# The first output projection in pairs of tiles, seven products of half size for eight

## The chip, the cores and the metric

The kernel runs on one core of one Trainium2 chip, as one program. The time is the device time of an execution in microseconds (us). An engine is written PE (TensorE's matmuls), PEld (its weight loads), DVE (VectorE), ACT (ScalarE), POOL (GpSimd) or SP (the engine whose queue issues most transfers). "The trace" is one profiled execution of the kernel before.

## The reference, cut to what matters

Two transformer blocks run one after the other on 1024 tokens of width 1024, all in float32: attention, convolution and memory attention, then a gated feed-forward net, and in the second block a mixture of 32 experts. The change lies in the first block, in the product of `mixed` with `w_out`:

```
def first_block(x, mem, positions, ...):
    h = x
    ...
    attn = ...        # (1, 1024, 512)
    c = ...           # (1, 1024, 256), the convolution's part
    mo = ...          # (1, 1024, 256), the memory's part
    mixed = jnp.concatenate([attn, c, mo], axis=-1)
    h = h + mixed @ w_out[l]
    f = rms_norm(h, ffn_norm_g[l]) @ w_up[l]
    f = depthwise_conv(f, ffn_dw_w[l], ffn_dw_b[l])
    fg, fu = jnp.split(f, 2, axis=-1)
    h = h + (jax.nn.silu(fg) * fu) @ w_down[l]
```

Everything after `h` (the first block's feed-forward net and the whole second block) needs this product.

## The kernel before

Activations lie feature by feature: a tile is 128 features (partitions) by T = 1024 tokens, and KD = 8 tiles make the width of 1024. The big buffer `big` (called `hidden` in `mid`) has KF = 22 such tiles. When `mid` begins, tiles 4 to 7 hold the attention's output, 12 and 13 the memory's, 14 and 15 the convolution's; the others hold queries, keys and values that nobody reads any more.

`mid` is one phase of the program. An all-engine barrier stands ahead of it and behind it. Each engine has its own list of instructions there, written out by hand, and semaphores tie the lists together. It does three things in a row.

1. **Projection.** For each of the n_po = 8 output tiles j, PE multiplies the weights `wp[:, j % 4]` (a ring of four tiles of 512 KB in the buffer `po_w`) with the eight tiles of `mixed`, once for each half of the tokens (BANK = 512, as much as one PSUM bank takes). These are 16 matmul calls of 128x512 for a tile (line 1201), 128 in all. A float32 call shows as two instructions in the trace. Four slots of two PSUM banks take turns.
2. **Sum and norm.** DVE adds the tile to `h` (line 1304), multiplies it with the norm's gain into `n[k]` (line 1306), and sums the squares (line 1298) that ACT makes (line 1261). `add_square(k)` stands for that sum, and the semaphore `sum_added` counts it. PE sums the eighth sum over partitions in 16 small instructions (line 1209, `token_sums`). Between the halves of the first up projection tile (line 1231) it does `token_sums` and `spread`.
3. **Up projection.** Tile pairs of `w_up` follow in 21 rounds of seven products of four calls each (line 1251). This is one level of Strassen's scheme already, with sums of weight quarters (lines 1329 to 1332) and of token halves (lines 1316 to 1319) on DVE, and products kept one by one (line 1340; the first of a round by ACT, line 1273).

SP's queue loads the first `w_up` tile, then weight tiles 4 to 7 of the projection (line 1178; each waits until PE is done with the tile four before it), then stores the eight tiles of `h` (line 1181), then loads the other `w_up` tiles. The order that matters in the projection is this:

```
for j in range(n_po):
    pe.wait_ge(wp_ready[j % 4], 16 * (j // 4 + 1))
    begin(("po", j))
    for a in (0, BANK):
        for k in range(KD):
            mm = nc.tensor.matmul(slot(("po", j))[:, a:a + BANK], wp[:, j % 4, k, :], mixed[k][:, a:a + BANK], ...)
    mm.then_inc(done, 1)
```

Of the kernel before, what the change touches and what calls it, by code (L numbers as in the profile page):

```python
# [12 lines left out]
ALU = mybir.AluOpType  # L13
# [75 lines left out]
def cols(ap):  # L89
    return [ap[:, k, :] for k in range(ap.shape[1])]  # L90
# [998 lines left out]
                norm("km", 1)  # L1089


def mid(nc, din, vecs, cst, h, mixed, hidden, po, V, w_down, down_ready, x_back, h_dram, h_back):

# [12 lines left out]
    with Phase(nc, tag) as ph:  # L1106
# [7 lines left out]
        wp, wp_ready = po.w, po.ready  # L1114
        ph.sems += wp_ready
        flat = wp[:].rearrange("p r k n -> p (r k n)")
        raw = flat[:, 0:2 * T].rearrange("p (s t) -> p s t", s=2)
        y = flat[:, 2 * T:4 * T].rearrange("p (s t) -> p s t", s=2)
        diag = flat[:, 0:T].rearrange("p (t n) -> p t n", t=TT)
# [10 lines left out]
        done, dve_kept, act_kept, scaled, squared, sum_added, tok_ready, tok_inverted, rstd_ready, step = (ph.sem(s) for s in (  # L1130
            "done", "dve_kept", "act_kept", "scaled", "squared", "sum_added", "tok_ready", "tok_inverted", "rstd_ready", "step"))
        middle, conved, silu_done, hid_done = (ph.sem(s) for s in ("middle", "conved", "silu_done", "hid_done"))
        h_stored, tsum_ready, wsum_ready, p1_kept, product_kept, raw_ready = (ph.sem(s) for s in (
            "h_stored", "tsum_ready", "wsum_ready", "p1_kept", "product_kept", "raw_ready"))

# [7 lines left out]
        def slot(x):  # L1143
            return ring[:, pos[x] % 4, :]

        def product_done(i, j):
            return n_po + 2 + 7 * (i - 1) + j + 1

        def bank(i, j):
            return banks[:, (7 * (i - 1) + j) % 8, :]  # L1150
# [12 lines left out]
        with nc.Block() as block:  # L1163
            @block.sync
            def _(sp):
                def load_up(i):
                    if i == 1:

                        sp.wait_ge(sum_added, KD)
                    if i >= 2:  # L1170

                        sp.wait_ge(hid_done, i - 1)
                    sp.dma_start(up[:, i % 2], din["w_up"][i]).then_inc(up_ready[i % 2], 16)

                load_up(0)
                for j in range(4, n_po):
                    sp.wait_ge(done, j - 3)
# [12 lines left out]
            @block.tensor  # L1190
            def _(pe):
                def begin(x):
                    if pos[x] >= 4:
                        wait_kept(pe, pos[x] - 4)

                for j in range(n_po):
                    pe.wait_ge(wp_ready[j % 4], 16 * (j // 4 + 1))
                    begin(("po", j))
                    for a in (0, BANK):
                        for k in range(KD):  # L1200
                            mm = nc.tensor.matmul(slot(("po", j))[:, a:a + BANK], wp[:, j % 4, k, :], mixed[k][:, a:a + BANK],  # L1201
                                                  start=(k == 0), stop=(k == KD - 1))
                    mm.then_inc(done, 1)

                def token_sums():
                    begin(("tok",))
                    pe.wait_ge(sum_added, KD)
                    for t in range(TT):
                        mm = nc.tensor.matmul(slot(("tok",))[:, t:t + 1], ssum[:, t * P:(t + 1) * P], cst["ones"][:, 0:1],
                                              start=True, stop=True)  # L1210
                    mm.then_inc(tok_ready, 1)

                def spread():
                    begin(("rstd",))
                    pe.wait_ge(tok_inverted, 1)
                    for a in (0, BANK):
                        mm = nc.tensor.matmul(slot(("rstd",))[:, a:a + BANK], cst["ones"],
                                              diag.rearrange("p t n -> p (t n)")[:, a:a + BANK], start=True, stop=True)
                    mm.then_inc(rstd_ready, 1)

                pe.wait_ge(up_ready[0], 16)
                for s in range(2):
                    x = ("f", 0, s)
                    begin(x)
                    for a in (0, BANK):
                        if a:
                            (token_sums, spread)[s]()
                        for k in range(KD):
                            if (s, a) == (0, 0):
                                pe.wait_ge(scaled, k + 1)  # L1230
                            mm = nc.tensor.matmul(slot(x)[:, a:a + BANK], up[:, 0, (2 * k + s) * P:(2 * k + s + 1) * P],
                                                  n[k][:, a:a + BANK], start=(k == 0), stop=(k == KD - 1))
                    mm.then_inc(done, 1)

                for i in range(1, n_up):
                    pe.wait_ge(up_ready[i % 2], 16 * (i // 2 + 1))
                    s1, s2, s3, s4 = wsum[i % 2]
                    products = [(quarter(i, 0, 0), B[0][0]), (quarter(i, 0, 1), B[1][0]), (s2, tsum[1]), (s3, tsum[2]),
                                (s1, tsum[0]), (s4, B[1][1]), (quarter(i, 1, 1), tsum[3])]
                    for j, (wj, bj) in enumerate(products):  # L1240
                        q = 7 * (i - 1) + j
                        if q >= 8:
                            wait_product_kept(pe, *divmod(q - 8 + 7, 7))
                        elif q % 2 == 0:
                            wait_kept(pe, 8 + q // 2)
                        if j == 2:
                            pe.wait_ge(wsum_ready, i)
                            if i == 1:
                                pe.wait_ge(tsum_ready, 1)
                        for k in range(4):  # L1250
                            mm = nc.tensor.matmul(bank(i, j), wj[:, k, :], bj[:, k, :], start=(k == 0), stop=(k == 3))  # L1251
# [37 lines left out]
            def _(dve):  # L1289
# [3 lines left out]
                def add_square(k):  # L1293
# [8 lines left out]
                for k in range(n_po):  # L1302
                    dve.wait_ge(done, k + 1)
                    V_.tensor_tensor(h[:, k, :], slot(("po", k)), h[:, k, :], ALU.add).then_inc(dve_kept, 1)
                    dve.wait_ge(dve_kept, k + 1)
                    V_.tensor_scalar(n[k], h[:, k, :], vecs["ffn_g"][:, k:k + 1], None, ALU.mult).then_inc(scaled, 1)
                    if k:
                        add_square(k - 1)
# [50 lines left out]
                for i in range(n_up):  # L1359
# [2 lines left out]
                        assemble(i)  # L1362
                    for s in range(2):
                        if i == 0:
                            dve.wait_ge(done, n_po + s + 1)
# [1828 lines left out]
def program(nc, din, out, upto=99):  # L3194
    small, tables = constants()
    with ExitStack() as ctx:
# [21 lines left out]
        with ExitStack() as stack:  # L3218
# [27 lines left out]
            with ExitStack() as short:  # L3246
# [4 lines left out]
                mixed = cols(proj[:, 4:8, :]) + cols(conv) + cols(proj[:, 12:14, :])  # L3251
                mid(nc, din, vecs, cst, h, mixed, big, w_po, V, V[:, 0:KF * P], down_ready, x_back, h_dram, h_back)
# [28 lines left out]
def lay_out(x):  # L3281
# [8 lines left out]
    def wrows(w):  # L3290
# [17 lines left out]
         "w_out": wtiles(x["w_out"][0]), "w_down": wtiles(x["w_down"][0])}  # L3308
# [63 lines left out]
```

## Time and profile before

| | |
|---|---|
| median of 3 runs | 3159.12 us (3155.45 to 3160.69) |
| the profiled execution | 3164.65 us: a span of 3162.6 us, and 2.05 us around it |
| PE busy in the span | 2974.3 us (94%) |
| DVE, ACT, POOL busy | 1453.0 us (46%), 882.1 us (28%), 89.7 us (3%) |
| mean granted clock of TensorE | 0.971 of 2.4 GHz |

The busy share of PE is a mean over many stages. What a change in one stage is worth has to be read in that stage: from PE's timeline there, from what PE waited for, and from what follows. The granted clock is given as a share of full speed: 1.00 is the 2.4 GHz level, 0.50 the 1.2 GHz level. Matmuls are pipelined, so an instruction's own duration (592 ns) is longer than the distance from one start to the next, and it is this distance that counts in a stream.

### The profile page before, as it was taken

What the parts mean: (1) busy time and instruction counts of PE and PEld (TensorE: products, weight loads), DVE (VectorE), ACT (ScalarE), POOL (GpSimd) and SP (SyncE); (2) the same over time, 40 slices, a digit from 0 to 9 for tenths busy, and PEclk for the clock granted to TensorE, in tenths of its full rate; (3) what the DMA queues carried; (4) which work ended last, traced back from release to release, by engine and by line L of the source; (5) the groups of instructions that cost most, each with busy time, mean ns of one, the idle gap of its engine ahead of it and who ended that gap; (6) DMA issues with size and microseconds to landing.
All of it is one profiled execution on the core that took longest, in us unless ns stands there. A gap on an engine that the chain in (4) does not pass through costs nothing. (4 is left out here: it accounts for less than half of the span.)

```text
span 3162.6 us, 42500 instructions
## 1 busy us (share of the span) xinstructions
PE 2974.3 (94%) x17632; PEld 1719.7 (54%) x17632; DVE 1453.0 (46%) x1915; ACT 882.1 (28%) x1594; POOL 89.7 (3%) x106
## 2 busy tenths in 40 slices
PE   8999899999999998999999998987889799999996
PEld 4434444444444443444454445554455499999994
DVE  7834676146666664444553007757664501111113
ACT  2111676111111113344200116645531221212121
POOL 0000000000000000000000000003000000000002
PEclk9999999999999999999999999988989899999998
DMA  3112901111111114332231000010200399999994
GB/s 128 50 47 40 291 1 81 67 40 49 45 40 40 54 40 183 145 139 112 87 80 60 27 0 1 1 43 13 84 16 10 132 389 401 403 399 402 399 390 170
DMA packets 110766, 403.03 MB, mean 127 GB/s; under 512 B 8800, under 2 KB 21600, under 8 KB 105792
## 3 DMA queue, kind: packets, MB, share of 16 engines
q1 hardware_dynamic: 90832, 367.57, 31.2%
q0 software_dynamic: 6000, 21.37, 2.1%
q10 hardware_dynamic: 13824, 12.59, 1.2%
q8 instruction: 74, 1.21, 0.2%
q14 instruction: 36, 0.29, 0.0%
HBM read 364.79 MB, written 51.38 MB: 132 GB/s over the span
## 5 line engine op out<-in xcount | busy, mean ns | idle before, releaser
L2827 PE MATMUL ex_up_ps<-big,ex_xT 128*32 128x384 f32 x3072 | 345.3, 490 | 16.9 <-DMA big<-in_w_eup 7.5
L2829 PE MATMUL ex_up_ps<-big,ex_xT 128*32 128x128 f32 x3072 | 349.5, 274 | 0.0
L2829 PEld LDWEIGHTS ex_up_ps<-big,ex_xT 128*32 128x32 f32 x3072 | 331.9, 110 | 0.5
L1584 PE MATMUL dn_acc<-big,V 128*128 128x512 f32 x704 | 304.3, 595 | 1.6 <-PEq L43 1.6
L1584 PEld LDWEIGHTS dn_acc<-big,V 128*128 128x128 f32 x704 | 134.3, 191 | 169.9 <-issue 169.9
L1251 PE MATMUL fm_ring<-h,V 128*128 128x512 f32 x504 | 219.7, 592 | 0.0
L678 PE MATMUL f_acc<-h,f_w 128*128 128x512 f32 x416 | 184.1, 603 | 0.0
L470 DVE TENSOR_SCALAR_CACHE_REDUCE h<-ad_s_ps 128x1280 f32<-128x1280 f32 x64 | 92.9, 1488 | 190.7 <-PE ad_s_ps L350 190.7
L2829 PE MATMUL ex_y_ps<-ex_wd,ex_hT 128*32 128x128 f32 x1536 | 174.6, 274 | 0.0
L2827 PE MATMUL ex_y_ps<-ex_wd,ex_hT 128*32 128x384 f32 x1536 | 172.5, 490 | 0.8 <-DVE ex_hT L2962 0.8
L2829 PEld LDWEIGHTS ex_y_ps<-ex_wd,ex_hT 128*32 128x32 f32 x1536 | 168.7, 111 | 0.4
L1251 PEld LDWEIGHTS fm_ring<-h,V 128*128 128x128 f32 x504 | 95.8, 190 | 120.5 <-issue 120.5
L1282 ACT ACTIVATE po_w<-po_w,fm_up 128x1024 f32<-128x1024 f32 x44 | 54.3, 1233 | 342.8 <-DVE po_w L1355 340.7
L2827 PEld LDWEIGHTS ex_up_ps<-big,ex_xT 128*32 128x32 f32 x3072 | 127.5, 110 | 28.3 <-issue 21.4
L678 PEld LDWEIGHTS f_acc<-h,f_w 128*128 128x128 f32 x416 | 79.7, 193 | 101.8 <-issue 101.7
L2918 ACT ACTIVATE big<-ex_up_ps 128x384 f32<-128x384 f32 x32 | 15.7, 490 | 420.1 <-PE ex_up_ps L2829 420.1
L1201 PE MATMUL fm_ring<-big,po_w 128*128 128x512 f32 x256 | 110.1, 592 | 1.4 <-PEq L43 1.4
L2970 DVE TENSOR_TENSOR big<-big,ex_up_ps 128x384 f32<-128x384 f32 x32 | 17.7, 554 | 196.7 <-PE ex_up_ps L2829 196.7
L1685 ACT ACTIVATE dn_prod<-dn_prod 128x1024 f32<-128x1024 f32 x96 | 100.7, 1049 | 18.8 <-DVE dn_prod L1791 18.5
L468 DVE CUSTOM_DVE_ANT_0 a_prob<-a_s_ps,dil 128x1024 f32<-128x1024 f32 x64 | 75.8, 1222 | 61.7 <-PE a_s_ps L350 61.7
L2976 DVE TENSOR_TENSOR big<-ex_y_ps,big 128x768 f32<-128x768 f32 x32 | 30.6, 957 | 154.2 <-PE ex_y_ps L2829 154.2
L2910 ACT ACTIVATE ex_xT<-ex_x_ps,mod,a 128x96 f32<-128x96 f32 x264 | 88.6, 441 | 46.3 <-PE ex_x_ps L2838 46.3
(504 smaller groups left out, 4743.8 us busy)
## 6 DMA issues: line engine op xcount, KB each, us to landing
big<-in_w_eup SPq DMA_DIRECT2D x32, 4096.0 KB, 23.0
ex_wd<-in_w_edown SPq DMA_DIRECT2D x32, 2048.0 KB, 22.8
fm_up<-in_w_up SPq DMA_DIRECT2D x22, 1028.0 KB, 4.8
y_dram<-in_cos SPq DMA_DIRECT2D x1, 21504.0 KB, 73.4
dn_tail<-in_w_mod SPq DMA_DIRECT2D x32, 512.0 KB, 7.0
V<-in_w_down SPq DMA_DIRECT2D x8, 1408.0 KB, 6.6
y_dram<-big ACTq DMA_DIRECT2D x32, 288.0 KB
dn_tail<-in_w_in SPq DMA_DIRECT2D x17, 512.0 KB, 4.4
```

The source lines that it names most:

```text
L468: ins = V.tensor_tensor_reduce(p, s, b, 1.0, 3.0e38, ALU.add, ALU.min, low)
L470: ins = V.tensor_scalar(p, s, 1.0 if diff is None else -SCALE, 3.0e38, ALU.mult, ALU.min, accum_out=low)
L678: mm = nc.tensor.matmul(acc[:, j % 2, a:a + width], w[:, j % R, k, :], src[:, k, a:a + width], start=(k == 0), stop=(k == KD - 1))
L1201: mm = nc.tensor.matmul(slot(("po", j))[:, a:a + BANK], wp[:, j % 4, k, :], mixed[k][:, a:a + BANK], start=(k == 0), stop=(k == KD - 1))
L1251: mm = nc.tensor.matmul(bank(i, j), wj[:, k, :], bj[:, k, :], start=(k == 0), stop=(k == 3))
L1282: nc.scalar.activation(y[:, s, :], raw[:, s, :], ACT.Identity, bias=taps[:, 4 * s + 3:4 * s + 4], scale=taps[:, 4 * s + 1:4 * s + 2]).then ...
L1584: mm = nc.tensor.matmul(o[:, x * BANK:(x + 1) * BANK], wd[j % 2][:, k * P:(k + 1) * P], hidden[:, k, x * BANK:(x + 1) * BANK], start=(k == ...
L1685: last = nc.scalar.activation(prod[:, m % 2, a, :], prod[:, m % 2, a, :], ACT.Copy, accum_out=mod[:, m:m + 1, a])
L2827: nc.tensor.matmul(o[32 * g:32 * g + 32, 0:W], rows(g), w[:, 0:W], start=first, stop=last)
L2829: mm = nc.tensor.matmul(o[BR:P, g * P:(g + 1) * P], rows(g), w[:, W:BANK], start=first and g == 0, stop=last and g == GR - 1)
L2910: ins = nc.scalar.activation(xT[:, u, k, :], x_ps[:, k, 0:BR], ACT.Identity, bias=shift[:, k:k + 1], scale=a2[:, k:k + 1])
L2976: nc.vector.tensor_tensor(y[:, u], y_ps[:, :, 0:W], r["gate5"], ALU.mult).then_inc(y_kept, 1)
```

## The change

The eight output tiles are taken two at a time, as four pairs m. Within a pair the 1024 input features are split into two halves of four tiles, the output tiles are the two halves of the other side, and the tokens are split into two halves of 512. That makes a 2x2 product of blocks, and it is done with seven products of four calls (28 calls) where the plain form takes eight (32 calls). For this:

- PE runs 112 calls, product by product, into eight PSUM banks in turn (`po_bank`).
- DVE makes, for each pair, four sums of weight quarters (`po_sums`, 128x512 each), and once four sums of token blocks (`po_T`, 128x2048 each). For each pair it puts the products together by eleven sums of 128x512 on half tiles of `h`, where one sum of 128x1024 for each tile stood.
- ACT copies the first product of each pair out of PSUM (`keep_first`), between its squares.
- The sums are kept in tiles of `hidden` that nobody reads any more (0 to 3, 8 to 11, 16 to 21). The convolution's and the memory's rows of `w_out` change places when the weights are packed on the host, so that the second half of `mixed` is one block, tiles 12 to 15.
- Loads of weight tiles 4 to 7 now wait until PE is done with all seven products of the pair two before.

```
-                for j in range(n_po):
...
+                for m in range(n_po // 2):
+                    for j in (2 * m, 2 * m + 1):
+                        pe.wait_ge(wp_ready[j % 4], 16 * (j // 4 + 1))
+                    s1, s2, s3, s4 = po_S[m % 2]
+                    products = [(po_quarter(m, 0, 0), po_B[0][0]), (s4, po_B[1][1]), (po_quarter(m, 0, 1), po_B[1][0]),
+                                (s1, po_T[0]), (s3, po_T[2]), (s2, po_T[1]), (po_quarter(m, 1, 1), po_T[3])]
+                    for j, (wj, bj) in enumerate(products):
+                        if m and j < 3 and (m, j) != (1, 0):
+                            pe.wait_ge(po_kept, 7 * (m - 1) + (0, 1, 6)[j])
+                        if m and j == 1:
+                            pe.wait_ge(po_first, m)
+                        if j == 1:
+                            pe.wait_ge(po_wsum, m + 1)
+                        if m == 0 and j >= 3:
+                            pe.wait_ge(po_tsum, (1, 2, 3, 4)[j - 3])
+                        for k in range(4):
+                            mm = nc.tensor.matmul(po_bank(m, j), wj[:, k, :], bj[:, k, :], start=(k == 0),
+                                                  stop=(k == 3))
+                        mm.then_inc(po_done, 1)
...
             def _(act):
+                def keep_first(m):
+                    act.wait_ge(po_done, 7 * m + 1)
+                    nc.scalar.activation(po_P[m % 2], po_bank(m, 0), ACT.Copy).then_inc(po_first, 1)
+                keep_first(0)
                 for k in range(KD):
+                    if k % 2 == 0 and k // 2 + 1 < n_po // 2:
+                        if k >= 2:
+                            act.wait_ge(dve_kept, k)
+                        keep_first(k // 2 + 1)
...
+                def po_sums(m):
+                    s1, s2, s3, s4 = po_S[m % 2]
+                    A = [[po_quarter(m, x, y) for y in range(2)] for x in range(2)]
+                    for j in (2 * m, 2 * m + 1):
+                        dve.wait_ge(wp_ready[j % 4], 16 * (j // 4 + 1))
+                    st.done(V_.tensor_tensor(s1, A[1][0], A[1][1], ALU.add))
+                    st.done(V_.tensor_tensor(s2, s1, A[0][0], ALU.subtract))
+                    V_.tensor_tensor(s3, A[0][0], A[1][0], ALU.subtract)
+                    V_.tensor_tensor(s4, A[0][1], s2, ALU.subtract).then_inc(po_wsum, 1)
+                po_sums(0)
+                for out_, in0, in1, n_ in ((po_T[0], po_B[0][1], po_B[0][0], 1), (po_T[2], po_B[1][1], po_B[0][1], 2),
+                                           (po_T[1], po_B[1][1], po_T[0], 3), (po_T[3], po_T[1], po_B[1][0], 4)):
+                    V_.tensor_tensor(out_, in0, in1, ALU.subtract).then_inc(po_tsum, 1)
+                    dve.wait_ge(po_tsum, n_)
...
+                    dve.wait_ge(po_first, m + 1)
+                    kept(V_.tensor_tensor(h11, h11, po_P[m % 2], ALU.add), 1)
+                    kept(V_.tensor_tensor(h11, of(2), h11, ALU.add), 2)
+                    if m + 1 < n_po // 2:
+                        po_sums(m + 1)
+                    kept(V_.tensor_tensor(u, of(5), po_P[m % 2], ALU.add), 3)
+                    kept(V_.tensor_tensor(v, of(4), u, ALU.add), 4)
+                    st.done(V_.tensor_tensor(u, of(3), u, ALU.add))
+                    st.done(V_.tensor_tensor(h22, h22, v, ALU.add))
+                    kept(V_.tensor_tensor(h22, of(3), h22, ALU.add), 5)
+                    st.done(V_.tensor_tensor(h12, h12, u, ALU.add))
+                    kept(V_.tensor_tensor(h12, of(1), h12, ALU.add), 6)
+                    dve.sem_inc(dve_kept, 1)
+                    V_.tensor_scalar(n[ca], h[:, ca, :], vecs["ffn_g"][:, ca:ca + 1], None, ALU.mult).then_inc(scaled, 1)
+                    st.done(V_.tensor_tensor(h21, h21, v, ALU.add))
+                    kept(V_.tensor_tensor(h21, h21, of(6), ALU.subtract), 7)
+                    dve.sem_inc(dve_kept, 1)
+                    V_.tensor_scalar(n[cb], h[:, cb, :], vecs["ffn_g"][:, cb:cb + 1], None, ALU.mult).then_inc(scaled, 1)
+                    if m:
+                        add_square(ca - 1)
+                    add_square(ca)
+                add_square(KD - 1)
```

In the fences below `big` is `hidden`, `fm_ring` is the PSUM, `po_w` the ring of weights.

On PE the whole projection before, and what follows it:

```order
L1201 MATMUL fm_ring<-big,po_w 128x512 x128
L1231 MATMUL fm_ring<-V,fm_up 128x512 x4
L1231 MATMUL fm_ring<-fm_n,fm_up 128x512 x4
L1209 MATMUL fm_ring<-pack,fm_ssum 128x1 x8
```

On PE its last pair now (a row with `po_w` has plain weights, one without has sums of them), and what follows:

```order
L1233 MATMUL fm_ring<-big,po_w 128x512 x8
L1233 MATMUL fm_ring<-big 128x512 x4
L1233 MATMUL fm_ring<-big,po_w 128x512 x4
L1233 MATMUL fm_ring<-big 128x512 x12
L1233 MATMUL fm_ring<-big,po_w 128x512 x4
L1263 MATMUL fm_ring<-V,fm_up 128x512 x4
L1263 MATMUL fm_ring<-fm_n,fm_up 128x512 x4
L1241 MATMUL fm_ring<-pack,fm_ssum 128x1 x8
```

One run of 128 calls has become four runs of 28 (the first row holds the last product of the pair before too); the up projection and the token sums behind it stand where they stood.

On DVE the last output tile before, up to the token's inversion:

```order
L1304 TENSOR_TENSOR h<-fm_ring,h 128x1024
L1306 TENSOR_SCALAR fm_n<-h,vec 128x1024
L1298 TENSOR_TENSOR fm_ssum<-fm_ssum,fm_up 128x1024 x2
L1311 RECIPROCAL fm_tok<-fm_tok 128x8
L1312 TENSOR_TENSOR po_w<-pack,fm_tok 128x1024
```

On DVE the last pair now, from the sum that needs its sixth product:

```order
L1377 TENSOR_TENSOR big<-fm_ring,big 128x512
L1378 TENSOR_TENSOR big<-fm_ring,big 128x512
L1379 TENSOR_TENSOR big<-fm_ring,big 128x512
L1380 TENSOR_TENSOR h<-h,big 128x512
L1381 TENSOR_TENSOR h<-fm_ring,h 128x512
L1382 TENSOR_TENSOR h<-h,big 128x512
L1383 TENSOR_TENSOR h<-fm_ring,h 128x512
L1385 TENSOR_SCALAR fm_n<-h,vec 128x1024
L1386 TENSOR_TENSOR h<-h,big 128x512
L1387 TENSOR_TENSOR h<-h,fm_ring 128x512
L1389 TENSOR_SCALAR fm_n<-h,vec 128x1024
L1340 TENSOR_TENSOR fm_ssum<-fm_ssum,fm_up 128x1024 x3
```

Where four operations stood between the projection's end and the last sum of squares, fourteen stand between the sixth product of the last pair and that sum.

## Rows read from the trace of the kernel before

**Rows 1.** The page's first part: busy time, share of the span, instructions.

```profile
PE 2974.3 (94%) x17632; PEld 1719.7 (54%) x17632; DVE 1453.0 (46%) x1915; ACT 882.1 (28%) x1594; POOL 89.7 (3%) x106
```

**Rows 2.** Stretches: length, busy times (instructions), PEclk, DMA share, GB/s.

```profile
563.60:673.60 110.00, 109.99 (x257) 48.78 (x258) 19.51 (x19) 7.40 (x7) 0.00 (x0) 1.00 0.17 62
760.00:1000.00 240.00, 240.00 (x561) 106.30 (x560) 160.18 (x181) 38.79 (x41) 0.00 (x0) 1.00 0.13 44
2600.00:3000.00 400.00, 389.52 (x6776) 376.82 (x6770) 46.63 (x68) 73.00 (x207) 25.77 (x46) 1.00 1.03 401
```

**Rows 3.** PE's timeline at the projection's two ends (start, length, instruction, idle before).

```profile
563.61 28.56 PE L1201 MATMUL fm_ring<-big,po_w 128*128 128x512 f32 x66 [1.44 <-PEq L43]
...
673.55 3.60 PE L1231 MATMUL fm_ring<-V,fm_up 128*128 128x512 f32 x8
676.99 3.60 PE L1231 MATMUL fm_ring<-fm_n,fm_up 128*128 128x512 f32 x8
680.42 1.84 PE L1209 MATMUL fm_ring<-pack,fm_ssum 128*128 128x1 f32 x16
```

**Rows 4.** DVE's timeline behind the projection's last matmul.

```profile
673.83 1.23 DVE L1304 TENSOR_TENSOR h<-fm_ring,h 128x1024 f32<-128x1024 f32 x1 [10.59 <-PE fm_ring L1201]
675.09 0.75 DVE L1306 TENSOR_SCALAR fm_n<-h,vec 128x1024 f32<-128x1024 f32 x1
675.76 2.48 DVE L1298 TENSOR_TENSOR fm_ssum<-fm_ssum,fm_up 128x1024 f32<-128x1024 f32 x2
```

**Rows 5.** DVE's timeline: a large sum, then the weight sums of a later round.

```profile
684.05 2.28 DVE L1316 TENSOR_TENSOR h<-V 128x2048 f32<-128x2048 f32 x1
...
915.68 0.69 DVE L1329 TENSOR_TENSOR V<-fm_up 128x512 f32<-128x512 f32 x1
916.41 0.69 DVE L1330 TENSOR_TENSOR V<-V,fm_up 128x512 f32<-128x512 f32 x1
917.13 0.69 DVE L1331 TENSOR_TENSOR V<-fm_up 128x512 f32<-128x512 f32 x1
917.74 0.68 DVE L1332 TENSOR_TENSOR V<-fm_up,V 128x512 f32<-128x512 f32 x1
918.34 0.68 DVE L1340 TENSOR_TENSOR po_w<-fm_ring,V 128x512 f32<-128x512 f32 x1
```

**Rows 6.** Groups by line: ACT's squares (count, busy us, mean ns, idle), and its kept products.

```profile
L1261 ACT ACTIVATE fm_up<-h 128x1024 f32<-128x1024 f32 x7 | 7.4, 1057 | 88.7 <-DVE h L1304 88.7
...
L1273 ACT ACTIVATE V<-fm_ring x21: 576/578/597, 708.2 to 1192.0; 128x512 f32<-128x512 f32 x21
```

**Rows 7.** DVE and PE behind the barrier of a later phase (timelines).

```profile
2255.47 0.69 DVE L2340 TENSOR_SCALAR big<-big 128x1024 f32<-128x1024 f32 x1 [0.73 <-PEq L43]
...
2255.47 1.96 PE L2131 MATMUL go_ps<-big 128*128 128x512 f32 x4 [1.47 <-PEq L43]
```

**Rows 8.** PE's timeline, and stretches behind small pauses (columns as in rows 2).

```profile
143.33 0.58 PE L711 MATMUL f_M<-pack,f_msum 128*128 128x1 f32 x4 [1.61 <-ACTq L839]
...
144.30:147.70 3.40, 3.40 (x6) 1.32 (x5) 3.33 (x3) 1.06 (x1) 0.00 (x0) 0.51 0.02 5
147.70:150.00 2.30, 2.30 (x7) 1.10 (x6) 2.23 (x3) 0.00 (x0) 0.00 (x0) 0.98 0.00 0
...
526.60:533.50 6.90, 6.18 (x26) 3.32 (x22) 5.39 (x28) 4.71 (x19) 0.00 (x0) 0.51 1.02 407
...
563.60:567.00 3.40, 3.39 (x8) 1.61 (x9) 0.00 (x0) 0.00 (x0) 0.00 (x0) 1.00 0.71 225
...
682.30:686.00 3.70, 3.70 (x9) 1.62 (x9) 3.30 (x3) 0.27 (x1) 0.00 (x0) 1.00 0.00 0
```

**Rows 9.** Transfers: KB each and us to landing; the experts' first load.

```profile
po_w<-in_w_out SPq DMA_DIRECT2D x8, 512.0 KB, 3.2
...
h<-in_x SPq DMA_DIRECT2D x1, 4096.0 KB, 16.6
...
2504.32 20.40 SPq L1977 DMA_DIRECT2D big<-in_w_eup  x2
```

More of the change, by code:

```diff
@@ L1089, in _, with mid @@
                 norm("km", 1)
-def mid(nc, din, vecs, cst, h, mixed, hidden, po, V, w_down, down_ready, x_back, h_dram, h_back):
+def mid(nc, din, vecs, cst, h, hidden, po, V, w_down, down_ready, x_back, h_dram, h_back):
     tag = "fm"
@@ L1116, in mid @@
         flat = wp[:].rearrange("p r k n -> p (r k n)")
+        mixed = [hidden[:, 4:8, :], hidden[:, 12:16, :]]
+        po_B = [[x[:, :, y * BANK:(y + 1) * BANK] for y in range(2)] for x in mixed]
+        po_T = [hidden[:, x:x + 2, :].rearrange("p a (b n) -> p (a b) n", b=2) for x in (8, 10, 16, 18)]
+        po_S = [[hidden[:, 2 * x + y // 2, y % 2 * BANK:(y % 2 + 1) * BANK].rearrange("p (k n) -> p k n", k=4) for y in range(4)]
+                for x in range(2)]
+        po_P = [hidden[:, 20, x * BANK:(x + 1) * BANK] for x in range(2)]
+        po_U = [hidden[:, 21, x * BANK:(x + 1) * BANK] for x in range(2)]
+        first_half, last_half = slice(0, BANK), slice(BANK, T)
         raw = flat[:, 0:2 * T].rearrange("p (s t) -> p s t", s=2)
@@ L1132, in mid @@
         middle, conved, silu_done, hid_done = (ph.sem(s) for s in ("middle", "conved", "silu_done", "hid_done"))
+        po_done, po_kept, po_tsum, po_wsum, po_first = (ph.sem(s) for s in ("po_done", "po_kept", "po_tsum", "po_wsum", "po_first"))
         h_stored, tsum_ready, wsum_ready, p1_kept, product_kept, raw_ready = (ph.sem(s) for s in (
@@ L1146, in product_done, with po_bank, po_quarter @@
         def product_done(i, j):
-            return n_po + 2 + 7 * (i - 1) + j + 1
+            return 2 + 7 * (i - 1) + j + 1
+        def po_bank(m, j):
+            return banks[:, (7 * m + j + 4) % 8, :]
+        def po_quarter(m, tile, half):
+            return wp[:, (2 * m + tile) % 4, 4 * half:4 * half + 4, :]
         def bank(i, j):
@@ L1176, in _ @@
                 for j in range(4, n_po):
-                    sp.wait_ge(done, j - 3)
+                    sp.wait_ge(po_done, 7 * (j // 2 - 1))
                     sp.dma_start(wp[:, j % 4], din["w_out"][j].rearrange("p (k n) -> p k n", k=KD)).then_inc(wp_ready[j % 4], 16)
@@ L1192, in begin @@
                 def begin(x):
-                    if pos[x] >= 4:
-                        wait_kept(pe, pos[x] - 4)
-                for j in range(n_po):
[L1197 to L1203, printed above, removed]
+                    if x == ("f", 0, 0):
+                        pe.wait_ge(po_kept, 7 * (n_po // 2 - 1) + 1)
+                        pe.wait_ge(po_first, n_po // 2)
+                    else:
+                        pe.wait_ge(dve_kept, n_po)
+                for m in range(n_po // 2):
[17 more added lines that the diff above has]
+                        mm.then_inc(po_done, 1)
                 def token_sums():
@@ L1299, in add_square @@
                         dve.wait_ge(sum_added, k + 1)
-                dve.wait_ge(x_back, 16)
[L1302 to L1308, printed above, removed]
+                def po_sums(m):
[7 more added lines that the diff above has]
+                    V_.tensor_tensor(s4, A[0][1], s2, ALU.subtract).then_inc(po_wsum, 1)
@@ new lines, in _, with of, kept @@
+                po_sums(0)
[3 more added lines that the diff above has]
+                    dve.wait_ge(po_tsum, n_)
+                dve.wait_ge(x_back, 16)
+                u, v = po_U
+                for m in range(n_po // 2):
+                    ca, cb = 2 * m, 2 * m + 1
+                    h11, h12, h21, h22 = (h[:, c, x] for c in (ca, cb) for x in (first_half, last_half))
+                    def of(j):
+                        dve.wait_ge(po_done, 7 * m + j + 1)
+                        return po_bank(m, j)
+                    def kept(ins, j):
+                        ins.then_inc(po_kept, 1)
+                        dve.wait_ge(po_kept, 7 * m + j)
+                    dve.wait_ge(po_first, m + 1)
[19 more added lines that the diff above has]
+                    add_square(ca)
@@ L1364, in _ @@
                         if i == 0:
-                            dve.wait_ge(done, n_po + s + 1)
+                            dve.wait_ge(done, s + 1)
                             V_.tensor_tensor(raw[:, s, :], slot(("f", i, s)), rstd[:], ALU.mult).then_inc(dve_kept, 1)
@@ L3250, in program @@
                 attention(nc, "am", cst, 2, proj[:, 12:14, :], [(km, NMEM)], vm, NMEM // P, ahead=x_again)
-                mixed = cols(proj[:, 4:8, :]) + cols(conv) + cols(proj[:, 12:14, :])
-                mid(nc, din, vecs, cst, h, mixed, big, w_po, V, V[:, 0:KF * P], down_ready, x_back, h_dram, h_back)
+                mid(nc, din, vecs, cst, h, big, w_po, V, V[:, 0:KF * P], down_ready, x_back, h_dram, h_back)
             if upto == 2:
@@ L3307, in lay_out @@
          "w_km": wtiles(x["w_mem_kv"][0][:, 0:256]), "w_vm": wrows(x["w_mem_kv"][0][:, 256:512]),
-         "w_out": wtiles(x["w_out"][0]), "w_down": wtiles(x["w_down"][0])}
+         "w_out": wtiles(np.concatenate([x["w_out"][0][0:512], x["w_out"][0][768:1024], x["w_out"][0][512:768]], axis=0)), "w_down": wtiles(x["w_down"][0])}
     up = x["w_up"][0].reshape(KD, P, 2, KF, P).transpose(3, 1, 0, 2, 4).reshape(KF, P, KD * 2 * P)
```

## The prediction
> **What bounds the kernel now.** I read the busy times first: PE is busy 94% of the span [rows 1], so a matmul taken away can be worth its time, if its own stage is bound by PE. So I went to that stage. In the table of stretches the projection shows PE busy 109.99 of 110.00 us at a granted clock of 1.00 (the 2.4 GHz level), with DVE busy 19.51 us of it and ACT 7.40 [rows 2]. PE's timeline says where it begins and ends: the first matmul starts at 563.61, the first of the up projection at 673.55 [rows 3]. That is 109.94 us for 128 calls, 0.859 us a call. Nothing else waits there for anything but PE: DVE sat idle 10.59 us before the last tile's sum [rows 4]. Behind the stage, in the rounds of the up projection, PE is again busy 240.00 of 240.00 us [rows 2]. So what the stage gets shorter moves on, as far as PE finds everything ready behind it.
>
> What it has to find ready is read from three rows. PE starts the token sums at 680.42, 6.87 us behind the projection's end [rows 3]. DVE's last sum of squares ends at 675.76 + 2.48 = 678.24 [rows 4]. So the token sums have 2.2 us of slack.
>
> **What goes.** 16 of 128 calls: 16 x 0.859 = **13.7 us**. The 112 left take 96.2 us, a product of four calls 3.44, a pair 24.05. That calls of four, into changing banks, with waits ahead of each product, run at the same pace is shown by the up projection's rounds, which are made in just that way and leave PE no idle time [rows 2].
>
> **What is added and lies beside PE.** A sum of 128x512 on DVE takes 0.69 us; the next starts 0.72 us after it where it waits for it, and 0.61 where it doesn't (917.13 to 917.74) [rows 5].
> - The first pair needs its weight sums at PE's second product. Behind a barrier DVE starts with PE, both at 2255.47 in a later phase [rows 7]. Four sums take 2.7 us, PE's first product 3.44. Cover: 0.7 us. If it fails, PE waits the difference once.
> - The four token sums, 2.28 us each [rows 5], end some 5.0, 7.3, 9.6 and 12.0 us after the start; PE asks for them at 10.3, 13.7, 17.2 and 20.6. They cost nothing.
> - In a pair DVE does 15 half sums (10.8 us), two products with the gain (1.3 us; start to start 0.67 [rows 4]) and two sums of squares (2.5 us): 14.6 of 24.05 us. It isn't the bound.
> - PE's third product of a pair waits for the sixth kept sum of the pair before. DVE begins 0.28 us behind PE's end (673.55 to 673.83 [rows 3, 4]) at the sixth product, and seven half sums make 5.0 us: 5.3 us. PE gets there after the seventh product and two more, 10.3 us. Cover: 5.0 us.
> - ACT copies the first product of the next pair (0.58 us, [rows 6]) ahead of the square of this one. That square (1.06 us) then ends some 8.8 us behind the sixth product, 0.7 us after DVE could use it. DVE's waits of 0.7 us lie in its 9 us of free time. What waits behind them is the next pair's first sum, which PE needs 20 us later.
> - SP's queue: a weight tile lands 3.2 us after its issue [rows 9]. Tiles 4 and 5 are issued at the end of the first pair, and DVE asks for them 10.3 us later. The stores of `h` queue behind these loads, but the last one goes when the last tile is kept, as now. `x` (16.6 us to land [rows 9]) is issued before the memory's attention and is there.
>
> **What comes onto the path.** The last pair. Behind its sixth product DVE has 0.28 us of lag, nine half sums (9 x 0.72 = 6.5), two products with the gain (2 x 0.67 = 1.3) and three sums of squares (3 x 1.24 = 3.7, from 2.48 for two [rows 4]): 11.8 us. The eighth square (1.06 us [rows 6]) lies beside the second of these sums. PE has the seventh product (3.44) and the first half of the up projection's tile (6.87): 10.3 us. So the token sums, which had 2.2 us of slack, are late: PE waits **1.5 us**. Its eighth input tile, which it asks for 9.4 us behind the sixth product, is there at 8.1.
>
> The bounds of this wait: every half sum at 0.61 instead of 0.72 leaves 0.5; every half sum at the distance of a full one, 1.26 (673.83 to 675.09 [rows 4]), makes it 6.4. I take 0.72, since behind each of the nine DVE waits for it, as behind the first two weight sums [rows 5], and the tile's size is the same. Here a rule of the Trainium skill says something else: in VectorE: DVE Perf Modes, section The DRAIN you can't avoid, a semaphore wait between chained operations costs nothing extra. The trace disagrees with it here by 0.11 us an operation; by the rule the wait would be 0.5 us and the forecast 1.0 us lower.
>
> **The clock behind that wait.** At 143.33 PE had been idle for 1.61 us, then ran four matmuls of one column, as the token sums do; in the next stretch, 144.30 to 147.70, the granted clock was 0.51 (the 1.2 GHz level), and 0.98 after it [rows 8]. PE, busy throughout, lost 0.49 x 3.4 = 1.7 us. Against that: after 1.44 us of idle time with full matmuls behind it the clock stayed 1.00 (563.60 to 567.00), and after the token sums without a pause too (682.30 to 686.00) [rows 8]. The new place has both, the pause and 16 matmuls of one column (1.84 us [rows 3]), so it is nearest to 143.33: I take **1.7 us**. The ends are 0, and 3.4 as behind the fall at 526.60, where the clock was 0.51 for 6.9 us [rows 8].
>
> **The sum.** -13.7 + 1.5 + 1.7 = -10.5 us. The profiled execution took 3164.65, which would become 3154.1. It stands 5.5 us above the median of the three runs, 3159.12; the same saving from the median gives **3148.6 us**.
>
> **The rivals.**
> 1. *The token sums are in time, or the clock holds.* For it: the wait is a difference of 11.8 and 10.3, and each half sum counts nine times; at 0.61 it is 0.5 us. Against it: both sums that are waited for there have 0.72 or 0.73 [rows 5]. Saving 12.2 to 13.7; at 13.2, 3145.9 us.
> 2. *DVE's chain is longer than its rows.* Half sums at the distance of full ones, so 6.4 us of waiting and a clock that falls for longer (3.4): 13.7 - 6.4 - 3.4 = 3.9, 3155.2 us. For it: no half sum of `h` is in the trace, and DVE, ACT and PE hand over at every product. Against it: the rows at 915 to 918 were taken beside a PE that was never idle. Even then the cover of 5.0 us inside the pairs holds (7 x 0.54 = 3.8).
> 3. *The other side: the clock falls in the pairs.* If PE paused for a moment at the products, the clock would go to 1.2 GHz again and again. Place: the waits at the first three products of each pair. Price: 1.7 us for each fall [rows 8]. It decides from eight falls on (13.7 us), and makes the kernel slower by over 0.2% from twelve, three in each pair: 13.7 - 20.4 = -6.7, 3165.8 us. The Trainium skill has such a case, in TensorE: Matmul & The Clock Gate, section A second HAM failure mode: psum-queue depth-cycling: a PE that goes through the PSUM banks and idles briefly between groups of matmuls has its clock swing between its two levels. The trace speaks against it: the rounds of the up projection go through eight banks with the same waits, and from 760 to 1000 the clock was 1.00 [rows 2].
> 4. *The time is saved and lost again later.* The experts' stage is bound by transfers (DMA share 1.03, 401 GB/s [rows 2]); if its transfers began at a fixed time, nothing would arrive at the end: 3159 us. Against it: its first load is issued at 2504.32 [rows 9], in SP's queue behind all that the earlier phases issue, so it moves with them. I found no transfer that is issued early and still waited for late.
>
> **How the numbers follow.** A measurement of this kernel can tell about 0.2%, 6.3 us, from no change. Forecast (saving 8 to 12.2): 0.60. Rival 1: 0.20. Rival 2: 0.13, of which a third saves over 6.3. Rival 3: 0.03. Rival 4: 0.04. Faster by over 0.2%: 0.60 + 0.20 + 0.04, less 0.02 for the scatter of the medians (the runs before lie 5 us apart): 0.82. Slower: 0.03, and 0.01 for what none of these covers: 0.04. The rest, 0.14, is no change. The range reaches from rival 1 to rival 2, 3145.5 to 3155.2, with some 2 us more below for scatter: 3143.5 to 3155.5.
>
> **What would show it.** In the profile after, the projection from its first matmul to the up projection's should be 96.2 us with no idle time on PE; a pause inside it is rival 2, a clock below 1.00 there rival 3. PE should be idle 1.5 us before the token sums, and wait there for DVE's sum of squares; the clock should fall behind them for about 3.4 us. From the up projection's second tile to the end the two traces should differ by a shift. The forecast is wrong if the stage ends under 12 us earlier and PE was not idle, if the wait at the token sums is over 3 us, or if the stage gains 10 us and the end doesn't.

## The result and the profile after

The changed kernel takes **3147.01 us** (median of 6 runs, 3142.74 to 3149.31) where the kernel before takes 3159.9 beside it (6 runs, 3155.45 to 3166.81): a ratio of 0.9955, with a 95% interval of 0.994 to 0.997. It is faster by 12.9 us. The prediction was 3148.6, a saving of 10.5. Its profiled execution took 3149.31 us, with a span of 3147.4 and a mean granted clock of 0.973.

PE's timeline after, at the same places as [rows 3]. The columns are start, length, instruction and idle time before it:

```profile
563.31 3.67 PE L1233 MATMUL fm_ring<-big,po_w 128*128 128x512 f32 x8 [1.60 <-PEq L43]
566.81 3.60 PE L1233 MATMUL fm_ring<-big 128*128 128x512 f32 x8
...
656.08 3.60 PE L1233 MATMUL fm_ring<-big,po_w 128*128 128x512 f32 x8
659.51 3.60 PE L1263 MATMUL fm_ring<-V,fm_up 128*128 128x512 f32 x8
662.95 3.60 PE L1263 MATMUL fm_ring<-fm_n,fm_up 128*128 128x512 f32 x8
668.31 1.92 PE L1241 MATMUL fm_ring<-pack,fm_ssum 128*128 128x1 f32 x16 [1.77 <-DVE fm_ssum L1340]
670.09 5.38 PE L1263 MATMUL fm_ring<-V,fm_up 128*128 128x512 f32 x8
675.30 3.60 PE L1263 MATMUL fm_ring<-fm_n,fm_up 128*128 128x512 f32 x8
...
694.19 3.60 PE L1283 MATMUL fm_ring<-V,fm_up 128*128 128x512 f32 x8
```

The projection runs from 563.31 to 659.51, 96.20 us. Half an up projection tile later PE waits 1.77 us for DVE's sum of squares, and the eight instructions at 670.09 last 5.38 us where their kind lasts 3.60. Stretches of the same trace (length; busy time of PE, PEld, DVE, ACT, POOL; granted clock; DMA share; GB/s) show why:

```profile
563.30:659.50 96.20, 96.19 (x224) 42.64 (x225) 55.87 (x70) 8.28 (x10) 0.00 (x0) 1.00 0.19 66
...
671.10:674.00 2.90, 2.90 (x5) 1.02 (x4) 2.90 (x2) 0.00 (x0) 0.00 (x0) 0.50 0.44 176
674.00:680.00 6.00, 6.00 (x15) 2.68 (x14) 5.93 (x4) 0.00 (x0) 0.00 (x0) 1.00 0.00 0
```

In the projection PE is busy throughout at full clock, as in [rows 2], while DVE's busy time rises from 19.51 to 55.87 us. Behind the pause the clock is at its 1.2 GHz level until 674. DVE's timeline in the last pair shows what PE waited for:

```profile
656.35 0.69 DVE L1377 TENSOR_TENSOR big<-fm_ring,big 128x512 f32<-128x512 f32 x1 [9.61 <-PE fm_ring L1233]
657.08 0.69 DVE L1378 TENSOR_TENSOR big<-fm_ring,big 128x512 f32<-128x512 f32 x1
...
660.70 0.69 DVE L1383 TENSOR_TENSOR h<-fm_ring,h 128x512 f32<-128x512 f32 x1
661.54 0.75 DVE L1385 TENSOR_SCALAR fm_n<-h,vec 128x1024 f32<-128x1024 f32 x1
662.21 0.68 DVE L1386 TENSOR_TENSOR h<-h,big 128x512 f32<-128x512 f32 x1
662.93 0.69 DVE L1387 TENSOR_TENSOR h<-h,fm_ring 128x512 f32<-128x512 f32 x1
663.76 0.75 DVE L1389 TENSOR_SCALAR fm_n<-h,vec 128x1024 f32<-128x1024 f32 x1
664.43 3.73 DVE L1340 TENSOR_TENSOR fm_ssum<-fm_ssum,fm_up 128x1024 f32<-128x1024 f32 x3
```

The chain runs from the sixth product's end (656.08, where PE begins the seventh) to 664.43 + 3.73 = 668.16: 12.08 us. PE's own work in that time is 3.43 + 6.87 = 10.3. The half sums start 0.72 to 0.73 us apart, except where a semaphore increment of its own stands between two operations: 0.84 (660.70 to 661.54) and 0.83 (662.93 to 663.76).

From here on **the stage** is the time from the projection's first matmul to the up projection's first round: 704.53 - 563.61 = 140.92 us before, 694.19 - 563.31 = 130.88 after. It gives 10.04 us. PE's timeline before, from the token sums on to the first round, continues [rows 3]:

```profile
682.13 3.68 PE L1231 MATMUL fm_ring<-V,fm_up 128*128 128x512 f32 x8
685.64 3.60 PE L1231 MATMUL fm_ring<-fm_n,fm_up 128*128 128x512 f32 x8
...
704.53 3.60 PE L1251 MATMUL fm_ring<-V,fm_up 128*128 128x512 f32 x8
```

So the 10.04 us close by starts of PE: 13.74 in the projection (109.94 to 96.20), less 1.93 at the pause (from 662.95 to 668.31 are 5.36 us, where 3.43 stood), less 0.07 in the token sums (1.78 where 1.71 stood), less 1.70 behind them (5.21 where 3.51 stood). **The later stretch** is the rest, from the down projection's first matmul to the end of the span: 3162.6 - 1223.4 = 1939.2 before, 3147.4 - 1213.1 = 1934.3 after.

### The profile page after: what moved, and what is told of

The parts are those of the page before. It is cut to its first block and busy times, and to the rows that moved or that the text cites. A ratio compares the mean times of both kernels' runs of the same rounds, so it can differ in the third digit from the quotient of the medians.

```text
span 3147.4 us, 42539 instructions
## 1 busy us (share of the span) xinstructions
PE 2957.7 (94%) x17600; PEld 1710.2 (54%) x17600; DVE 1493.0 (47%) x1971; ACT 884.9 (28%) x1598; POOL 90.0 (3%) x106
## 5 line engine op out<-in xcount | busy, mean ns | idle before, releaser
L3046 DVE COPY ex_hT<-ex_h_ps 128x384 f32<-128x384 f32 x32 | 17.8, 557 | 172.6 <-PE ex_h_ps L2941 172.6
```

Source lines behind the costliest of these rows:

```text
L3046: nc.vector.tensor_copy(hT[:], h_ps[:]).then_inc(hT_ready, 1)
```

## The experiments

The theory was the prediction's sum: the 16 calls give their whole time, a late chain on DVE takes back a pause, and the pause takes back a fall of the clock. Each experiment changes one of these terms. The stage is compared first, since a total of this kernel scatters more than most terms are worth.

| kernel | stage | pause before the token sums | total, median (runs) | ratio to before, 95% |
|---|---|---|---|---|
| before | 140.92 | none | 3159.56 (22), 3159.94 (15) | |
| changed, once more | 130.89 | 1.78 | 3145.65 (5) | 0.9956, 0.9942 to 0.9971 |
| plain, 112 calls | 127.18 | none | 3177.22 (4) | 1.0057, 1.004 to 1.0074 |
| sums later | 127.18 | none | 3141.69 (5) | 0.995, 0.9937 to 0.9964 |
| sums later, again | 127.18 | none | 3142.52 (5) | 0.9949, 0.9935 to 0.9964 |
| filled wait | 129.19 | filled | 3151.61 (10) | 0.9975, 0.9966 to 0.9985 |
| square earlier | 129.63 | 0.51 | 3148.27 (5) | 0.9964, 0.9951 to 0.9977 |
| longer chain | 134.70 | 3.95 | 3154.28 (10) | 0.9982, 0.9973 to 0.9992 |
| longer pairs | 133.62 | 1.77 | 3147.55 (10) | 0.9964, 0.9952 to 0.9976 |

**The 16 calls alone.** The kernel before, with seven of the eight tiles of `mixed`:

```
-                        for k in range(KD):
+                        for k in range(KD - 1):
...
-                                                  start=(k == 0), stop=(k == KD - 1))
+                                                  start=(k == 0), stop=(k == KD - 2))
```

> The kernel before with the projection cut to seven of its eight input tiles: 112 plain calls instead of 128, none of the sums, copies and waits of the change. It leaves out the last 128 input features of the projection. Theory (the 16 calls are worth their time on PE, all of it, where nothing is added): the projection 112 x 0.859 = 96.2 us, the token sums in time as before, clock 1.00, the stage 140.92 - 13.7 = 127.2 us, the total 13.7 us under the kernel before, up to 5 us either way by the scatter of the later stages. Rival (part of the time is given back behind the stage): the stage 127.2 us, but the first matmul of the down projection comes less than 13 us earlier, counted from the projection's first matmul.

PE's timeline of this kernel:

```profile
563.92 96.37 PE L1201 MATMUL fm_ring<-big,po_w 128*128 128x512 f32 x224 [1.45 <-PEq L43]
660.12 3.60 PE L1231 MATMUL fm_ring<-V,fm_up 128*128 128x512 f32 x8
663.56 3.60 PE L1231 MATMUL fm_ring<-fm_n,fm_up 128*128 128x512 f32 x8
666.99 1.84 PE L1209 MATMUL fm_ring<-pack,fm_ssum 128*128 128x1 f32 x16
...
691.10 3.60 PE L1251 MATMUL fm_ring<-V,fm_up 128*128 128x512 f32 x8
```

112 calls take 96.20 us in the plain order, as in the change's order. So seven products in changing banks, with their waits, cost PE nothing, and the stage is 13.74 us shorter. Up to the down projection nothing is given back: its first matmul comes 1209.9 - 563.9 = 646.0 us behind the projection's first, where 1223.4 - 563.6 = 659.8 stood. The total was expected 13.7 us lower and came out 17.3 higher, so that part of the expectation missed. It can't be compared: the experts' matmuls in the trace are x3264 where the change has x3072, as this kernel puts other values into `h`, by which the tokens are sent to experts.

**No pause.** The token sums move back by half a tile, behind work that doesn't need them (the spread stays):

```
-                        if a:
-                            (token_sums, spread)[s]()
+                        if (s, a) == (1, 0):
+                            token_sums()
+                        if (s, a) == (1, BANK):
+                            spread()
```

> The changed kernel with the token sums moved behind the second half of the first up projection tile, 8 calls (6.87 us) later on PE. The stage is measured from the projection's first matmul to the first round of the up projection: 140.92 us before, 130.88 with the change. Theory (DVE's chain is 1.77 us late for the token sums, and the clock falls because PE pauses there): no pause, granted clock 1.00 throughout, the stage 130.88 - 1.77 - 1.7 = 127.4 us, the total some 3.5 us under the changed kernel's (3143.5). Rival A (the one-column matmuls alone bring the clock down): no pause, but the clock still falls, 129.1 us. Rival B (the wait is made up for later): the stage gets shorter, the end of the program stays where it was.

PE's timeline, then a stretch behind the token sums:

```profile
659.70 3.60 PE L1265 MATMUL fm_ring<-V,fm_up 128*128 128x512 f32 x8
...
670.00 3.60 PE L1265 MATMUL fm_ring<-fm_n,fm_up 128*128 128x512 f32 x8
673.43 1.84 PE L1241 MATMUL fm_ring<-pack,fm_ssum 128*128 128x1 f32 x16
675.13 3.68 PE L1265 MATMUL fm_ring<-V,fm_up 128*128 128x512 f32 x8
...
690.67 1.88 PE L1285 MATMUL fm_ring<-V,fm_up 128*128 128x512 f32 x4
```

```profile
670.00:690.00 20.00, 20.00 (x60) 9.95 (x59) 12.87 (x8) 3.78 (x4) 0.00 (x0) 1.00 0.11 44
```

PE is busy through the token sums and the clock stays at 1.00: without the pause the same 16 small matmuls bring nothing down. The stage is 127.18, so the pause and what it does to the clock are all that stood between 10.04 and 13.74 us.

**The pause filled.** Two matmuls that nobody reads, ahead of the token sums:

```
+                        if a and s == 0:
+                            begin(("rstd",))
+                            for _ in range(2):
+                                nc.tensor.matmul(banks[:, 7, :], up[:, 0, 0:P], n[0][:, 0:BANK], start=True, stop=True)
```

> The changed kernel with two more matmul calls (1.72 us) ahead of the token sums, into a free PSUM bank that nobody reads. DVE's chain is as late as before, but PE isn't idle while it waits. Theory (the pause brings the clock down): idle under 0.2 us, clock 1.00, the stage 130.88 - 1.7 = 129.2 us, the total 1.7 us under the changed kernel's. Rival A (the one-column matmuls do it): the clock falls all the same, the stage 130.9 us.

PE's timeline, then a stretch around it:

```profile
664.34 1.88 PE L1261 MATMUL fm_ring<-V,fm_up 128*128 128x512 f32 x4
666.27 1.92 PE L1241 MATMUL fm_ring<-pack,fm_ssum 128*128 128x1 f32 x16
```

```profile
657.50:690.00 32.50, 32.44 (x88) 15.16 (x87) 22.33 (x19) 7.21 (x7) 0.00 (x0) 1.00 0.18 65
```

The fill starts at 664.34, the token sums at 666.27, with no idle time shown between. The clock is 1.00 over all of 657.50 to 690.00. The stage is 129.19, 1.69 less than with the idle pause. That is the clock's part alone, against 1.7 in the sum; the wait itself is still there, now as useless work. The total of 3151.61 doesn't follow the stage: 1.7 us under the change's were expected, and it is 4.6 above (the two were not timed beside each other). Why is open.

**A shorter chain.** One sum of squares goes ahead of the kept sums, where DVE has free time:

```
                         po_sums(m + 1)
+                    if m:
+                        add_square(ca - 1)
                     kept(V_.tensor_tensor(u, of(5), po_P[m % 2], ALU.add), 3)
...
-                    if m:
-                        add_square(ca - 1)
```

> The changed kernel with the first of the two sums of squares of a pair moved ahead of the sum that waits for the sixth product, into DVE's idle time; in the last pair one sum of 1.24 us leaves the chain. Theory: the pause 1.77 - 1.24 = 0.5 us, the stage 129.6 us if the clock falls, 127.9 if so short a pause doesn't bring it down; the total 1.2 to 3 us under the changed kernel's. Rival (DVE's order doesn't matter, PE waits for ACT's last square): the pause stays 1.8 us.

PE's timeline, and the stretch behind the pause:

```profile
665.96 1.92 PE L1241 MATMUL fm_ring<-pack,fm_ssum 128*128 128x1 f32 x16 [0.51 <-DVE fm_ssum L1340]
667.74 5.38 PE L1263 MATMUL fm_ring<-V,fm_up 128*128 128x512 f32 x8
```

```profile
669.50:672.70 3.20, 3.20 (x5) 1.17 (x4) 3.17 (x3) 0.00 (x0) 0.00 (x0) 0.53 0.18 75
```

The pause falls by 1.26 us, one sum's 1.24 [rows 4], to 0.51. The clock falls as it did after 1.77 us, and the same eight matmuls take 5.38. So in this one trace a third of the pause costs the whole of the clock's price. The total, 3148.27, is 1.3 us above the change's where 1.2 to 3 less was expected; its runs lie between 3139.72 and 3150.26.

**A longer chain.** Three half sums more ahead of the last sum of squares:

```
+                for _ in range(3):
+                    st.done(V_.tensor_tensor(u, u, v, ALU.add))
                 add_square(KD - 1)
```

> The changed kernel with three more half sums on DVE (3 x 0.72 = 2.2 us, results not used) ahead of the last sum of squares. Theory (PE waits for this chain, one for one): the pause 1.77 + 2.2 = 3.9 us; the stage 133.0 us if the clock falls once as now, up to 134.8 if it stays down for twice as long; the total 2.2 to 3.9 us over the changed kernel's. Rival (something else ends last at the token sums): the pause stays 1.8 us, the stage 130.9.

PE's timeline, and the stretch behind the pause:

```profile
673.51 3.39 PE L1241 MATMUL fm_ring<-pack,fm_ssum 128*128 128x1 f32 x16 [3.95 <-DVE fm_ssum L1340]
676.76 5.54 PE L1263 MATMUL fm_ring<-V,fm_up 128*128 128x512 f32 x8
```

```profile
674.00:680.70 6.70, 6.70 (x19) 4.54 (x20) 3.35 (x3) 0.27 (x1) 0.00 (x0) 0.51 0.46 160
```

The pause grows by 2.18 us, three half sums at 0.73. This time the clock is already low in the token sums (3.39 where they took 1.92) and stays low for 6.7 us. The stage is 3.82 us longer than the change's: 2.18 of waiting and 1.64 of clock. With the change's 1.70 the clock has cost 3.3 here, the upper end that the prediction set for it (3.4). The total is 7.3 us above the change's, where 2.2 to 3.9 were expected; the two were not timed beside each other.

**Pauses inside the pairs.** Eight half sums ahead of the sixth kept sum, in the first three pairs:

```
+                    if m + 1 < n_po // 2:
+                        for _ in range(8):
+                            st.done(V_.tensor_tensor(u, u, v, ALU.add))
                     kept(V_.tensor_tensor(h12, of(1), h12, ALU.add), 6)
```

> The changed kernel with eight more half sums on DVE (8 x 0.725 = 5.8 us, results not used) ahead of the sixth kept sum of pairs 0, 1 and 2; the last pair stays as it is. By the prediction DVE's chain has a cover of 5.0 us there (rivals 2 and 3 decide from that point on). Theory: PE pauses 0.8 us ahead of the third product of pairs 1, 2 and 3, 2.4 us in all, with full matmuls behind each pause; the clock stays 1.00 in the pairs, the stage is 130.88 + 2.4 = 133.3 us. Rival 3's mechanism: each of the pauses brings the clock down, three falls of 1.7 us more, 138.4 us. If the cover is larger than thought: no pause, 130.9 us.

PE's timeline at the first of the three places, then the stretch with all of them:

```profile
590.96 3.60 PE L1233 MATMUL fm_ring<-big 128*128 128x512 f32 x8
595.20 3.70 PE L1233 MATMUL fm_ring<-big,po_w 128*128 128x512 f32 x8 [0.64 <-DVE h L1386]
```

```profile
563.42:659.00 95.58, 93.65 (x217) 40.94 (x218) 69.38 (x89) 8.74 (x10) 0.00 (x0) 1.00 0.18 66
```

The third product now starts 595.20 - 590.96 = 4.24 us behind the second, 0.81 late. Eight half sums are 8 x 0.725 = 5.8 us, so 5.0 us of them were hidden, the cover of the prediction. The clock is 1.00 over all three pauses of 0.64 us, with full matmuls behind them; it falls only at the token sums, as in the change. The stage is 2.74 us longer for the three delays.

**The change and the later sums once more**, beside each other on one chip:

> The changed kernel once more, unchanged, beside the next one. Theory: the stage 130.9 us with one pause of 1.8 us and one fall of the clock, the total within 5 us of 3147.0; the stretch from the down projection's first matmul to the end, which the change doesn't touch, differs from trace to trace by some us (1939.2 us before, 1934.3 with the change). Rival (the change makes that stretch shorter): it is 1934.3 again, within 1 us.

> The kernel with the token sums 8 calls later, once more, on the same chip as the changed kernel. Theory: the stage 127.2 us as in its first run, the median 3.7 us under the changed kernel's, less than the scatter of single runs. Rival: no difference of the medians beyond 1 us, the 3.7 us are lost behind the stage.

Both stages come out within 0.01 us of the first time. The totals, 3145.65 (3143.85 to 3149.16) and 3142.52 (3141.25 to 3147.72), differ by 3.1 us for 3.7 in the stage; their ranges overlap. The version with later sums has the lower median in both of its timings, and it is the best of those tried.

**The kernel before, twice more.** The total saved 12.9 us and the stage 10.04. To see whether the rest belongs to the change, the kernel before was profiled again, with nothing edited:

> The kernel before, unchanged, profiled once more. Question: the stage (projection's first matmul to the first round of the up projection) gave 10.0 us, the whole kernel 12.9; the later stretch, from the down projection's first matmul to the end of the span, was 1939.2 us in the profiled execution before, and 1927.1 to 1935.4 us in the seven profiles of changed kernels with the same input. Theory (the rest is scatter of small pauses and clock falls in the unchanged stages): the stage is 140.9 +- 0.1 again, and the later stretch lies anywhere between 1927 and 1940, not tied to 1939.2. Rival (the later stages really are faster behind the changed projection): the later stretch is 1938 to 1941 again.

> The kernel before, unchanged, a third profile. Theory (scatter): the stage is 140.9 +- 0.1, the later stretch between 1927 and 1940, and the three profiles of this one kernel differ from each other by 2 us or more. Rival (the later stages are slower behind the plain projection): 1938 to 1941 in this one as well, so that the three agree within 2 us.

PE's timeline of the first of these, and where its down projection begins (a view of one tile):

```profile
core 0 of [0], span 3157.4 us
...
563.30 7.10 PE L1201 MATMUL fm_ring<-big,po_w 128*128 128x512 f32 x16 [1.45 <-PEq L43]
...
704.21 3.60 PE L1251 MATMUL fm_ring<-V,fm_up 128*128 128x512 f32 x8
```

```profile
L1584 PE MATMUL dn_acc<-big,V x12: 592/592/1190, 1223.0 to 1229.9; 128*128 128x512 f32 x12
```

Its stage is 140.91 and its later stretch 3157.4 - 1223.0 = 1934.4; the other's are 140.91 and 3155.8 - 1223.2 = 1932.6. The change's two profiles have 1934.3 and 1932.4. So the 1939.2 of the first profile before was its own, and the rival as it was put (1938 to 1941 again) falls. Over the six profiles of the five other edits with eight input tiles it lies between 1927.1 and 1935.4. That leaves a smaller difference possible: the mean is 1935.4 over the three profiles before, and 1931.6 over the eight of the change and its edits, and each group scatters by more than they differ.

## Why the prediction was right, and by how much it missed

**The bound and what goes.** PE was the bound, and 16 calls gave 13.74 us against 13.7. The plain order with 112 calls shows the same 96.20, so no part of it was lost to the products' waits.

**What lies beside PE.** All of the covers held: PE has no idle time in the projection. The first pair's weight sums began with PE, as forecast, and the second product was not late (566.81). The cover of 5.0 us at the third product was measured at 5.0. DVE waited 0.38 us in the first pair for ACT's square, where 0.7 was expected, in free time.

**The pause: mis-sized by a little.** The sum had 1.5 us; the profile shows 1.77 idle, and 1.93 by PE's starts. The chain took 12.08 us against 11.8. The difference is mostly in two places where a semaphore increment stands by itself behind a kept sum: 0.84 and 0.83 us from start to start, where each operation had been counted at 0.72. In [rows 4] the same kind of product with the gain follows its sum with a wait but no such increment, and starts 0.03 us behind the sum's end; here it starts 0.15 behind (660.70 + 0.69 to 661.54). The increments are in the diff, and the sum counted nothing for them. Nor did it count the 0.15 us from DVE's end (668.16) to PE's start (668.31). The eighth input tile was there 8.4 us behind the sixth product (663.76 + 0.75), not 8.1, and was still in time for 9.4. The choice of 0.72 itself held: the half sums that are waited for start 0.72 to 0.73 apart. This is where the prediction chose the row over the Trainium skill's page VectorE: DVE Perf Modes (section The DRAIN you can't avoid), by which the wait would have been 0.5 us; the trace decides for the row.

**The clock.** 1.7 us were taken for the fall, from the one earlier place with a pause and small matmuls behind it. The change shows 1.70 and the filled wait 1.69. Experiments bound it as the text did: 0 with no pause, twice as much with a pause of 3.95 us.

**The rivals.** Rival 1 (in time, or the clock holds) did not happen, but it is what the later sums make: a stage of 127.18. Rival 2 needed half sums at the distance of full ones; they are not. Rival 3 needed the clock to fall in the pairs. It does not fall even where the pauses are made, at 0.64 us each, some 25 us apart, with full matmuls behind; longer or more frequent ones weren't tried there. The Trainium skill's case (TensorE: Matmul & The Clock Gate, section A second HAM failure mode: psum-queue depth-cycling) is of a PE that idles between its groups of matmuls so often that the clock swings; no pause of this kernel's projection brought that about. Rival 4 (lost later) falls too: the later stretch is not longer.

**What is not explained by a step.** By its own steps the saving should be 13.74 - 1.93 - 0.07 - 1.70 = 10.04 us, 0.3% of the time, and the medians gave 12.9. The interval of the ratio, 0.994 to 0.997, takes in both: 10.04 of 3159.9 is a ratio of 0.9968. Taken alone, the 12.9 would lie in rival 1's band (12.2 to 13.7) and not in the forecast's (8 to 12.2); it is the stage that decides between them. So that the total came within 1.6 us of the forecast is partly luck: the stage gave 0.5 us less than the sum, and some 3 us came from elsewhere.

These 3 us stay open. They are not the scatter of one median alone: beside the kernel before the change saved 14.3 us the second time, and the later sums 17.9 and 17.4 where their stage gives 13.74. The other edits scatter about their stages: the longer pairs saved 5.1 more, the earlier square just its stage (11.3), the longer chain 0.9 less and the filled wait 3.8 less. The profiles show no place later on that the change speeds up clear of their own scatter, and the stretch ahead of the projection scatters too: its first matmul starts between 561.26 and 566.32 in the profiles. The runs of one kernel lie 5 to 14 us apart. In the filled wait the longest run has the lowest mean clock (3144.28 us at 0.974, 3157.4 at 0.968), which points to falls of the clock at other pauses; in the change's own runs that order does not show (3149.31 at 0.973, 3147.75 at 0.972). Whether some edits shift that scatter isn't shown: the profiled execution of the filled wait (3146.51) is not one of its long ones.

## What to carry to other kernels

Before an edit that trades PE's work for DVE's, follow the last piece of the stage by itself: here 13.7 us were earned over four pairs, and 3.7 given back behind the last one, because a chain that was covered everywhere else had no cover there. Then look for independent PE work to put in front of the consumer: moving 16 small matmuls back by half a tile gave all of it back. Where a term is smaller than the scatter of a whole run, compare the stage, between two landmarks of the trace; and profile the unchanged kernel more than once before explaining a rest.

## What the runs showed of the hardware

- A pause of 0.51 us with 16 one-column matmuls behind it (one trace) was followed by a fall of the clock to the 1.2 GHz level that cost the next eight instructions as much (5.38 us long in place of 3.60) as the fall after 1.77 us. Three pauses of 0.64 us and the 1.60 us ahead of the projection, all with full matmuls behind them, and the token sums without a pause, were followed by none. After 3.95 us the low level lasted 6.7 us.
- Where DVE issues a semaphore increment by itself between two chained operations, they start 0.84 and 0.83 us apart in place of 0.72, 0.11 us more.
- PE's idle time before a wait that ends on another engine reads 0.16 us short of what its starts show (1.77 and 1.93), since in a stream a matmul's modelled end lies behind the next one's start (eight instructions are 3.60 us long, and the next starts 3.43 us after the first).
